# Sixteen slots for the expert weights instead of six

### What is the reference?

```python
# w_gate_up (32, 1024, 2048), w_down (32, 1024, 1024), all float32
xn = rms_norm(x)
logits = xn @ w_router + b_router
top_val, top_idx = lax.top_k(logits, 4)
gates = softmax(top_val)
# for each expert e, over the tokens that chose it:
g, u = split(xb @ w_gate_up[e] + b_gate_up[e])
g = minimum(g, 7.0)
u = clip(u, -7.0, 7.0)
out = ((u + 1.0) * (g * sigmoid(1.702 * g))) @ w_down[e] + b_down[e]
x = x + gate-weighted sum of out
out = rms_norm(x, norm_final)
```

### What was edited?

The expert weights go through sixteen slots. Six are the ones of before; two are the first 8 KB per partition of the score buffers s1 and s5 (the gated rows move from s5 to s7); eight lie over the split buffers and operand halves of the dense stages. Eight slots (FIRST) hold the gate/up chunks of expert 0 and afterwards the down chunks of two experts, four each in turn; the other eight (LATE) hold the gate/up chunks of experts 1 to 31. All gate/up chunks of experts 0 and 1 are requested before the loop over the rounds, each once the dense stage's last user of its memory is done. In the loop, a gate/up chunk waits for the use of the one of the expert before, a down chunk for the one of two experts before. The loops run over pairs of experts. The order of requests and TensorE's work stay. The core of the diff:

```diff
+SLOTS_W = RAW + 2 + GU_CHUNKS
+_order = [(NDENSE + i) % RAW for i in range(RAW)]
+FIRST = _order[:2] + [RAW, RAW + 1] + _order[2:]
+LATE = [RAW + 2 + i for i in (0, 3, 1, 4, 2, 5, 6, 7)]
+DENSE_FILLS = [len(range(i, NDENSE, RAW)) if i < RAW else 0 for i in range(SLOTS_W)]
+
+
+def first_slot(r, k):
+
+    return FIRST[k], DENSE_FILLS[FIRST[k]] + r * (1 + EXPERTS // 2) + 1
+
+
+def gate_slot(r, e, k):
+
+    return LATE[k], r * (EXPERTS - 1) + e
+
+
+def down_slot(r, i, half, j):
+
+    at = FIRST[DN_CHUNKS * half + j]
+    return at, DENSE_FILLS[at] + r * (1 + EXPERTS // 2) + i + 2
...
-        whi = sb("whi", [P, SPL, CHUNK], F32R)
-        wlo = sb("wlo", [P, SPL, CHUNK], F32R)
-        act_hi_all = sb("act_hi", [P, KT * T], F32R)
-        act_lo_all = sb("act_lo", [P, KT * T], F32R)
+
+        late_at = (nc.sbuf_base + 31) // 32 * 32
+        late = sb("late", [P, GU_CHUNKS, CHUNK])
+        over = lambda name, shape, i: nc.alloc_sbuf_tensor_at(name, shape, F32R, offset=late_at + 4 * CHUNK * i)
+        whi = over("whi", [P, SPL, CHUNK], 0)
+        wlo = over("wlo", [P, SPL, CHUNK], SPL)
+        act_hi_all = over("act_hi", [P, KT * T], 2 * SPL)
+        act_lo_all = over("act_lo", [P, KT * T], 2 * SPL + 1)
         act_hi, act_lo = (a[:, :].rearrange("p (k t) -> p k t", t=T) for a in (act_hi_all, act_lo_all))
...
-        gated = s5[:, 0:D]
+        gated = s7[:, D:2 * D]
+        slots = [raw[:, i, :] for i in range(RAW)] + [s1[:, 0:CHUNK], s5[:, 0:CHUNK]] \
+            + [late[:, i, :] for i in range(GU_CHUNKS)]
...
-            def slot_used(r, e, i):
-
-                sp.wait_ge(S["chunk_used"], number(r, e, i) - (RAW - 1))
-
-            def gate_up_chunk(r, e, i, k):
-                slot_used(r, e, i)
-                sp.dma_start(raw[:, place(i) % RAW, :], w_gate_up[bass.ds(e * D + k * P, P), :])\
-                    .then_inc(loaded[place(i) % RAW], 16)
-
-            def down_chunk(r, e, i, k):
-                slot_used(r, e, i)
-                rows2 = w_down[bass.ds((e - 1) * D + k * 2 * P, 2 * P), :]
-                sp.dma_start(raw[:, place(i) % RAW, :].rearrange("p (f d) -> p f d", d=D),
-                             rows2.rearrange("(f p) d -> p f d", p=P)).then_inc(loaded[place(i) % RAW], 16)
-
-            for k in range(RAW):
-                slot_free(NDENSE - RAW + k)
-                sp.dma_start(raw[:, (NDENSE + k) % RAW, :], w_gate_up[k * P:(k + 1) * P, :])\
-                    .then_inc(loaded[(NDENSE + k) % RAW], 16)
+            def used(r, e, i):
+
+                sp.wait_ge(S["chunk_used"], number(r, e, i) + 1)
+
+            def load_gate_up(at, e, k):
+                sp.dma_start(slots[at], w_gate_up[bass.ds(e * D + k * P, P), :]).then_inc(loaded[at], 16)
+
+            def load_down(r, i, half, j):
+                at, _ = down_slot(r, i, half, j)
+                rows2 = w_down[bass.ds((i * 2 + half) * D + j * 2 * P, 2 * P), :]
+                sp.dma_start(slots[at].rearrange("p (f d) -> p f d", d=D),
+                             rows2.rearrange("(f p) d -> p f d", p=P)).then_inc(loaded[at], 16)
+
+            for k in range(GU_CHUNKS):
+                if FIRST[k] < RAW:
+                    slot_free(NDENSE - RAW + (FIRST[k] - NDENSE) % RAW)
+                else:
+                    sp.wait_ge(S["unit_done"], UNIT[("pT", "oT")[FIRST[k] - RAW]] + 4)
+                load_gate_up(FIRST[k], 0, k)
+            for k in range(GU_CHUNKS):
+                sp.wait_ge(S[USED[DENSE["o"] + min(1 + k // 2, 3)][0]], USED[DENSE["o"] + min(1 + k // 2, 3)][1])
+                load_gate_up(LATE[k], 1, k)
             sp.wait_ge(S["part_rest"], 2)
             sp.wait_ge(S["unit_done"], UNIT["xnT"] + 4)
             sp.dma_start(fin_g, norm_final).then_inc(S["in_fin"], 16)
             n = needed_rounds(sp)
             with sp.Fori(0, n) as r:
-                for k in range(RAW, GU_CHUNKS):
-                    gate_up_chunk(r, 0, DN_CHUNKS + k, k)
-                with sp.Fori(1, EXPERTS) as e:
+                for half in range(2):
+                    for j in range(DN_CHUNKS):
+                        used(r, 0, DN_CHUNKS + DN_CHUNKS * half + j)
+                        load_down(r, 0, half, j)
+                with sp.Fori(0, EXPERTS // 2 - 1) as i:
+                    for half in range(2):
+                        e = i * 2 + (1 + half)
+                        for k in range(GU_CHUNKS):
+                            used(r, e, k)
+                            load_gate_up(LATE[k], e + 1, k)
+                        for j in range(DN_CHUNKS):
+                            used(r, e, GU_CHUNKS + j)
+                            load_down(r, i + 1, half, j)
+                with sp.If(r + 1 < n):
                     for k in range(GU_CHUNKS):
-                        gate_up_chunk(r, e, k, k)
-                    for k in range(DN_CHUNKS):
-                        down_chunk(r, e, GU_CHUNKS + k, k)
-                for k in range(DN_CHUNKS):
-                    down_chunk(r, EXPERTS, k, k)
-                with sp.If(r + 1 < n):
-                    for k in range(RAW):
-                        gate_up_chunk(r + 1, 0, DN_CHUNKS + k, k)
+                        if k < DN_CHUNKS:
+                            used(r, EXPERTS - 1, GU_CHUNKS + k)
+                        else:
+                            used(r, EXPERTS, k - DN_CHUNKS)
+                        load_gate_up(FIRST[k], 0, k)
+                    for k in range(GU_CHUNKS):
+                        used(r, EXPERTS - 1, k)
+                        load_gate_up(LATE[k], 1, k)
...
-                with pe.Fori(1, EXPERTS) as e:
+
+                def expert(r, i, half):
+
+                    e = i * 2 + (1 + half)
                     input_ready(r, e)
                     for k in range(GU_CHUNKS):
                         if k == 2:
@@ -1218,25 +1257,30 @@
                         if k == 6:
                             pe.wait_ge(S["up_biased"], r * EXPERTS + e)
                             output(r, e, 1)
-                        gate_up(r, e, k, k)
+                        gate_up(gate_slot(r, e, k), k)
                     select(r, e + 1)
                     pe.wait_ge(S["h_ready"], r * EXPERTS + e)
                     for j in range(DN_CHUNKS):
                         if j == 2:
                             pe.wait_ge(S["added"], 2 * (r * BLOCKS + e) + 2)
                             turn(r, e)
-                        down(r, e, GU_CHUNKS + j, j)
-
+                        down(r, i, half, j)
+
+                with pe.Fori(0, EXPERTS // 2 - 1) as i:
+                    expert(r, i, 0)
+                    expert(r, i, 1)
+                last_pair = EXPERTS // 2 - 1
+                expert(r, last_pair, 0)
```

More of the change, by code:

```diff
@@ L182, in build @@
         y_rows = s7[:, 0:BANK]
-        wone = s7[:, D:D + TT * P].rearrange("p (t two c) -> p t two c", t=TT, two=2)
-        wturned = s7[:, D + TT * P:D + 2 * TT * P].rearrange("p (t q) -> p t q", t=TT)
+        wone = s7[:, BANK:BANK + TT * P].rearrange("p (t two c) -> p t two c", t=TT, two=2)
+        wturned = s7[:, BANK + TT * P:BANK + 2 * TT * P].rearrange("p (t q) -> p t q", t=TT)
         router_w = s9[:, 0:KT * EXPERTS].rearrange("p (k e) -> p k e", e=EXPERTS)
@@ L212, in build @@
         gT = sb("gT", [EXPERTS, T])
-        loaded = [sem(f"loaded{i}") for i in range(RAW)]
+        loaded = [sem(f"loaded{i}") for i in range(SLOTS_W)]
         names = """in_x in_cst in_bgu in_router in_fin
@@ L238, in number @@
             return r * PER_ROUND + e * PER_EXPERT + (CHUNKS_0 - DN_CHUNKS + i)
[L240 to L246, removed]
         def needed_rounds(eng):
@@ L1112, in _, with chunk_ready @@
             last.then_inc(S["unit_done"], 1)
-            def chunk_ready(r, e, i):
-                pe.wait_ge(loaded[place(i) % RAW], fills(r, e, i) * 16)
-                return raw[:, place(i) % RAW, :]
+            def chunk_ready(at, fills):
+                pe.wait_ge(loaded[at], fills * 16)
+                return slots[at]
             def halves(bank, x_tile, lower, upper, start, stop):
@@ L1122, in halves, with gate_up @@
                 return nc.tensor.matmul(ps[SLOTS:P, bank, :], x_tile, upper, start=start, stop=stop)
-            def gate_up(r, e, i, k):
-                w = chunk_ready(r, e, i)
+            def gate_up(at_fills, k):
+                w = chunk_ready(*at_fills)
                 for b in range(2):
@@ L1129, in gate_up, with down @@
                 last.then_inc(S["chunk_used"], 1)
-            def down(r, e, i, j):
-                w = chunk_ready(r, e, i)
+            def down(r, i, half, j):
+                w = chunk_ready(*down_slot(r, i, half, j))
                 for f in range(2):
@@ L1196, in _ @@
                 for k in range(GU_CHUNKS):
-                    gate_up(r, 0, DN_CHUNKS + k, k)
+                    gate_up(first_slot(r, k), k)
                 select(r, 1)
@@ L1234, in _ @@
                 pe.wait_ge(S["h_ready"], (r + 1) * EXPERTS)
```

(8 more changed lines are left out.)

### What did one profiled run look like?

The page is one execution under the profiler, slowest core; times in us unless marked ns, Lnnn a source line. Parts: engine busy times, 40 slices in busy tenths (PEclk is TensorE's granted clock), DMA queues, the critical chain, the costliest instruction groups (busy, mean ns, idle before and its releaser), DMA issues.

```text
span 1371.5 us, 19465 instructions
## 1 busy us (share of the span) xinstructions
PE 1233.9 (90%) x7545; PEld 607.1 (44%) x7545; DVE 455.5 (33%) x701; ACT 251.2 (18%) x350; POOL 239.7 (17%) x73
## 2 busy tenths in 40 slices
PE   6996989988869999999999999999999999899996
PEld 6895989878723322233222223322222332222232
DVE  4858591233333222222222222232222223222223
ACT  6433634344320000000000000000000000000001
POOL 5783478765120000000000000000000000000000
PEclk9998999999979999999999999999999999999998
DMA  9541535443148999999999999999999999999995
GB/s 377 195 160 56 215 129 193 171 170 138 39 167 355 418 418 418 417 417 418 419 418 418 418 417 417 418 418 418 418 419 417 417 417 419 418 418 419 417 417 225
DMA packets 80540, 461.22 MB, mean 336 GB/s; under 512 B 7280, under 2 KB 7296, under 8 KB 41216
## 3 DMA queue, kind: packets, MB, share of 16 engines
q1 hardware_dynamic: 80016, 459.83, 83.3%
q0 software_dynamic: 208, 0.54, 0.1%
q10 hardware_dynamic: 288, 0.45, 0.1%
HBM read 459.74 MB, written 1.05 MB: 336 GB/s over the span
## 4 chain that ended last, share of the span: by engine, by line
DMA 56%; PE 34%; DVE 6%; ACT 2%; issue 1%; SPq 0%; DVEq 0%; ACTq 0%
DMA raw<-in_w_down 29%; DMA raw<-in_w_gate_up 27%; PE ps L1121 12%; PE ps L1008 4%; PE ps L1010 4%; PE ps L1009 4%; DVE s L689 2%; PE ps L1042 2%; PE ps L1026 2%; PE ps L1028 2%; PE ps L1027 2%; DVE s L734 1%; PE ps L1172 1%; ACT whi L402 1%; DVE s L686 1%
## 5 line engine op out<-in xcount | busy, mean ns | idle before, releaser
L1121 PE MATMUL ps<-raw,s 128*64 128x512 f32 x1536 | 734.8, 606 | 68.7 <-DMA raw<-in_w_gate_up 53.1
L1122 PE MATMUL ps<-raw,s 128*64 128x512 f32 x1536 | 734.8, 606 | 0.0
L1121 PEld LDWEIGHTS ps<-raw,s 128*64 128x64 f32 x1536 | 180.9, 136 | 540.1 <-issue 242.9
L323 POOL TENSOR_TENSOR wlo<-raw,whi 128x2048 fp32r<-128x2048 f32 x47 | 226.8, 4834 | 129.5 <-ACT whi L402 129.5
L1122 PEld LDWEIGHTS ps<-raw,s 128*64 128x64 f32 x1536 | 180.9, 136 | 0.0
L1008 PE MATMUL ps<-act_hi,whi 128*128 128x256 f32 x576 | 166.2, 289 | 11.8 <-DVE act_lo L644 4.2
L904 DVE TENSOR_TENSOR res<-res,ps 128x1024 f32<-128x1024 f32 x66 | 80.6, 1221 | 276.4 <-PE ps L1172 276.4
L1009 PE MATMUL ps<-act_lo,whi 128*128 128x256 f32 x576 | 164.7, 286 | 0.0
L1010 PE MATMUL ps<-act_hi,wlo 128*128 128x256 f32 x576 | 164.6, 286 | 0.0
L553 ACT ACTIVATE s<-ps 128x512 f32<-128x512 f32 x64 | 34.7, 595 | 592.2 <-PE ps L1122 592.2
L1008 PEld LDWEIGHTS ps<-act_hi,whi 128*128 128x128 f32 x576 | 112.4, 195 | 13.4 <-issue 13.3
(11 more groups left out here) (166 smaller groups left out, 796.1 us busy)
## 6 DMA issues: line engine op xcount, KB each, us to landing
raw<-in_w_gate_up SPq DMA_DIRECT2D x256, 1024.0 KB, 12.7
raw<-in_w_down SPq DMA_DIRECT2D x128, 1024.0 KB, 12.8
raw<-in_dense SPq DMA_DIRECT2D x51, 1024.0 KB, 4.8
s<-in_mem SPq DMA_DIRECT2D x2, 512.0 KB, 5.1
res<-in_x SPq DMA_DIRECT2D x1, 1024.0 KB, 12.1
out<-res SPq DMA_DIRECT2D x2, 512.0 KB, 2.7
s<-in_norm_final SPq DMA_DIRECT2D x1, 512.0 KB, 3.6
cst<-in_consts ACTq DMA_DIRECT2D x1, 384.0 KB, 4.4
```

What stands on the lines that cost most here:

```text
L323: nc.gpsimd.tensor_tensor(wlo[:, m % SPL, :], raw[:, n % RAW, :], whi[:, m % SPL, :].bitcast(F32), ALU.subtract)\
L1121: nc.tensor.matmul(ps[0:SLOTS, bank, :], x_tile, lower, start=start, stop=stop)
L1122: return nc.tensor.matmul(ps[SLOTS:P, bank, :], x_tile, upper, start=start, stop=stop)
```

### What were the times without the change?

| | before |
|---|---|
| time, median of 3 runs | 1375.3 us (1372.0 to 1377.81) |
| time of the profiled execution | 1373.34 us |
| its span | 1371.5 us |
| TensorE busy | 1233.9 us (90%) |
| chain that ended last: DMA / PE | 56% / 34% |
| requests of w_gate_up, of w_down, of dense weights | 256, 128, 51 of 1024 KB |
| bytes moved, mean rate | 461.22 MB, 336 GB/s |

### What happened to the run time?

New time over old: 0.9883, so faster.

The changed kernel takes 1358.09 us (median of 4 runs, 1357.85 to 1360.95), against 1374.72 us before (median of 4 runs, 1372.0 to 1377.81): ratio 0.9883, 95% interval 0.9858 to 0.9908, that is 16.6 us faster. The span of the profiled run went from 1371.5 to 1356.1 us, 15.4 us less. The forecast was 1350 us with a range of 1345 to 1358.

The account below looks back on a forecast made before the run. The expert stage was taken as bound by the weight stream: 360 chunks remaining near 426 us take 904 us, to 1330 us, and the 16 us behind stay. That is 25 us less, forecast 1350 us, range 1345 to 1358.

Parts of the forecast that it names:

- Step one: Expert stage, 480 to 1340 us: bound by the weight stream at 418 GB/s, DMA share 1.02, a chunk taking 2.51 us.
- The counter-case: Expert stream: up to fifteen requests outstanding instead of five lower the rate to 405 GB/s, about 1379 us; slower 0.03.
- Step two: Stream's end: with 24 instead of 14 chunks requested near 426 us, it moves from 1355 to 1330 us.
- Step three: Closing work behind the last transfer: its 16 us stay, so the whole is 25 us less.
- its lead in some eleven experts: Expert stage: TensorE, needing 27.8 us an expert against the stream's 30.1, eats up the lead in some eleven experts.

### Why was the prediction right about the stream and wrong about the end behind it?

- Main cause of the 16.6 us: ten more expert chunks are in their slots when the experts begin, eight of them gate/up chunks of expert 1. With those eight not requested early, and all else as in the changed kernel, the time was 1374.3 us, ratio 1.0 to the kernel before (0.9991 to 1.001): they carry 16.2 us, of which 1.6 us are a faster TensorE clock in the closing stretch (below). The prediction named this cause, and was right in it. What the deeper buffer gives is yet more than 16.6 us: the stream ends 23.4 us sooner, the order of the requests takes 10.0 us of that back, and the clock adds 1.7 us in the profiled runs. In the run without the eight early chunks the stream still ended 8.7 us sooner than before, and the order of requests took all of it back.
- Step one, the stage is bound by the weight stream and the stream's rate stays: right. It moves 418 GB/s in both kernels from 480 us on. The counter-case, that a longer queue lowers the rate, did not happen, though a gate/up chunk now takes 20.6 us instead of 12.7 us from request to landing. Nor were fifteen requests outstanding, as that case had it: 20.6 to 25.9 us at 2.51 us a chunk (1.049 MB at 418 GB/s) give eight to ten at a time, an estimate.
- Step two, the stream's end comes 25 us sooner, near 1330 us: nearly right. It ended at about 1330.0 us instead of 1353.4 us, 23.4 us sooner. The prediction had put the old end at 1355 us, and took the DMA share of 0.51 between 1340 and 1372 us as agreeing with it; that share holds the 1.05 MB of results written at the end too, and without them 205 GB/s over 32 us are 13.2 us of stream, to 1353.2 us. In the profiled run the dense stages had already ended some 2 us later: the last dense request was issued at 300.8 us instead of 298.6 us. Runs with the same program up to that point differ in this by as much (the run with the last twelve requests reordered issued it at 298.4 us), so it is not put down to the change.
- Step three failed: "the 16 us after the last transfer stay". The 16 us were 2 us short for the kernel before, and they did not stay. The rest behind the stream's end, that is the time from there to the end of the span, was 18.1 us before and is 26.1 us now. The new loop requests each expert's four down chunks one expert before TensorE uses them, so they stand in front of the next gate/up chunks in the stream. Behind the last gate/up chunk the stream carries four chunks instead of eight, while TensorE has eight down chunks to use. The stream's end had moved by 23.4 us, but the last gate/up chunk was used at 1321.5 us instead of 1334.7 us, only 13.2 us sooner: about 23.4 minus the 10.0 us of four chunks. From there to the end it took 34.6 us against 36.8 us, of which 1.7 us are eight output products at a higher clock (below), and 13.2 plus 2.2 is the 15.4 us by which the span shrank. In all six traces of this case the stretch from the first use of the last gate/up chunk to the end took 34.5 to 36.8 us, whatever the order, while the rest behind the stream's end went from 17.8 to 27.7 us: the time follows that chunk.
- The proof is the run in which only the order of requests changed, from the middle of the expert stage on: 1349.8 us, 8.3 us less than the changed kernel, with the rest behind the stream at 17.8 us. The last gate/up chunk was used 9.1 us sooner there, close to the 10.0 us of four chunks; in the profiled runs 2.1 us were lost again behind it, as TensorE's clock fell in its closing stretch and not in the changed kernel's. 1349.8 us is the time that was forecast for an order that stays. The forecast came from reading the diff as keeping the order of requests; the new loop's requests, for the down chunks of e+1 in place of e, say otherwise.
- The order is not free to choose, though, where the slots are in two groups. With the old order in the whole stage the kernel took 1359.7 us: the restart then has 20 chunks requested instead of 24, since four down slots stay empty while the queue waits for a gate/up slot, and the stream ended at 1341.4 us. The order of the change is worth four chunks at the start and costs four at the end.
- TensorE used up its lead in some eleven experts, said the prediction; the trace shows its first wait for a chunk again between 575 and 590 us, after about six. It is the same miss: for gate/up chunks the lead was 25 minus 10 us, and at 2.3 us an expert that is about six and a half.
- A swap of the last twelve requests alone gave 1354.6 us, 3.5 us less. TensorE then was busy without a gap from 1290 to 1320 us, with early down chunks still to be used. An order that is to help at the end must be in place some experts earlier.

The Trainium skill says on its page "DMA: Bandwidth & Descriptors", section "Queues, rings and completion order", that an SDMA engine consumes the descriptors of a ring in ring order. The traces agree, as far as whole chunks show it: with four down chunks fewer ahead of it in the queue and the rate at 418 GB/s, the last gate/up chunk was used 9.1 us sooner (1312.4 instead of 1321.5 us). On such a queue the order of requests is a decision of its own.

### What carries over to other kernels?

A deeper prefetch into a stream-bound stage is worth at most its extra slots times the time of a chunk, and only as far as these chunks move while the stream would stand still, ahead of the stage or in a pause early in it: count what is requested at the last moment when all slots are full. Then read the order of requests against the order of use for every operand, and find the last chunk that the consumer must have before its closing work; the time follows that chunk and not the stream's last byte. Work that the consumer does behind it has to be covered by what is still in the stream.

### What did the runs show of the hardware?

The clock of TensorE differed in the closing stretch. Before, the eight output products (L1172) took 3.68 us, with a granted clock of 0.59 in their window; in the changed kernel the same eight (L1208) took 1.99 us at 1.00. First the kernel before, then the changed one, in the windows' columns:

```profile
1349.00:1353.20 4.20, 3.79 (x10) 1.32 (x12) 2.09 (x5) 0.00 (x0) 0.00 (x0) 0.59 1.01 403
```

```profile
1335.00:1338.00 3.00, 2.34 (x10) 0.89 (x12) 2.19 (x5) 0.00 (x0) 0.00 (x0) 1.00 0.00 0
```

Ahead of both TensorE had just waited about 3 us for the other engines. Ahead of that wait it had been waiting for the stream chunk by chunk in the kernel before, and had been busy 11.00 of 11 us in the changed kernel. That difference alone does not decide the clock. In the run that requested the eight gate/up chunks of expert 1 late, TensorE was just as busy ahead of the same wait, and its clock fell all the same; the eight products took 3.60 us:

```profile
1337.00:1348.00 11.00, 11.00 (x96) 4.78 (x92) 3.86 (x8) 1.18 (x3) 0.00 (x0) 1.00 0.72 286
```

```profile
1350.00:1354.00 4.00, 3.70 (x10) 1.19 (x12) 1.98 (x4) 0.00 (x0) 0.00 (x0) 0.57 0.00 0
```

From the start of the eight products to the end of the last down product it took 11.2 us in the four profiled runs where the clock fell, and 9.55 us in the two where it stayed at 1.00. What set them apart stays open. The 1.7 us are a side effect, and part of why the closing stretch behind the last gate/up chunk shrank by 2.2 us. The Trainium skill, page "TensorE: Matmul & The Clock Gate", section "What's actually happening", says that the array runs at either 1.2 or 2.4 GHz, set by how busy it has been lately; a mean of 0.59 over the window fits with most of it at the lower level.

The stream ran at 418 GB/s for more than 850 us with sixteen slots, where a chunk took 20.6 to 25.9 us from request to landing, as it did with six slots and 12.7 us.
